# Four delta heads' Z projections at a time in attention, and the late layer norms' parameters spread by TensorE

### What does this kernel compute?

```python
def mixing_block(h, mem, w_in, ...):
    proj = h @ w_in
    ...
    gdn_qkv, gdn_z, gdn_a, gdn_b, sb_qkv, mem_q = jnp.split(proj, [o1, o2, o3, o4, o5], axis=-1)
    ...
    z = gdn_z.reshape(B, T, GDN_HEADS, HEAD_DIM).astype(f32)
    o_gdn = (rms_norm(o_gdn, gdn_norm_w) * jax.nn.silu(z)).reshape(B, T, GDN_WIDTH)
    ...
    return o @ w_out
...
        mix = mixing_block(h, mem, ...)
        h = layer_norm(DEEPNORM_ALPHA * h + mix, ln1_w[l], ln1_b[l])
        ffn = peer_ffn(h, ...)    # 8 heads x 16 experts of each token, rows of u and v gathered
        h = layer_norm(DEEPNORM_ALPHA * h + ffn, ln2_w[l], ln2_b[l])
```

### What does the change do?

The Z weights of the eight delta heads are laid out anew: a unit holds four blocks of 128 rows and the columns of four heads. They are projected in the attention stage, two units per attention head, with the own tokens standing (64 columns of their high part beside 64 of their low part) and the weights, split into high and low, moving 512 columns at a time. The two halves are folded and turned by TensorE afterwards, and the result is kept for the delta values stage, whose stream of fills loses its Z part. Some tiles are laid over others. Weight and bias of the late norms are loaded as eight rows of 512 and spread over the partitions by a matmul with a column of the identity; ScalarE copies them out of PSUM. VectorE takes over a mask from GpSimd in attention, and the order of some splits changes.

```diff
-U_SQ, U_MQ, U_SK, U_SV = range(4)
+U_SQ, U_MQ, U_SK, U_SV, U_G = range(5)
 U_Q, U_K, U_V, U_Z = range(4)
+ATT_UNITS = [(U_SQ, 0), (U_MQ, 0), (U_SK, 0), (U_G, 0), (U_SV, 0)]
+ATT_UNITS += [x for s in range(1, SH) for x in ((U_SQ, s), (U_MQ, s), (U_G, 2 * s - 1), (U_SK, s), (U_G, 2 * s), (U_SV, s))] + [(U_G, GH - 1)]
 U_MIX = U_K
-UNITS_MEM, UNITS_KEYS, UNITS_ATT, UNITS_VALUES, UNITS_OUT, UNITS_Q = 2 * MH, GH, 4 * SH, 4 * GH, DB * GH // KQ, 2 * PH
+UNITS_MEM, UNITS_KEYS, UNITS_ATT, UNITS_VALUES, UNITS_OUT, UNITS_Q = 2 * MH, GH, 6 * SH, 3 * GH, DB * GH // KQ, 2 * PH
...
-VALUE_UNITS = [(U_V, 0), (U_Q, 0), (U_Z, 0)]
-VALUE_UNITS += [x for h in range(1, GH) for x in ((U_V, h), (U_Q, h), (U_Z, h), (U_MIX, h - 1))] + [(U_MIX, GH - 1)]
+IS_SPLIT = [True] * (UNITS_MEM + UNITS_KEYS) + [u in (U_SK, U_SV) for u, _ in ATT_UNITS]
+VALUE_UNITS = [(U_V, 0), (U_Q, 0)]
+VALUE_UNITS += [x for h in range(1, GH) for x in ((U_V, h), (U_Q, h), (U_MIX, h - 1))] + [(U_MIX, GH - 1)]
...
-FILLS = [[5, 5, 5, 5, 5, 5, 5, 6, 5, 5, 5, 5, 5, 6, 5, 5, 6]] * (GH - 2)
-FILLS += [[4, 5, 5, 4, 5, 5, 4, 5, 5, 5, 4, 5, 5, 5, 4, 5, 5]]
+FILLS = [[4, 4, 4, 4, 4, 4, 4, 5, 4, 4, 4, 5, 4, 4, 5, 4, 5]] * (GH - 2)
+FILLS += [[3, 4, 4, 4, 4, 4, 3, 4, 4, 4, 4, 4, 4, 4, 3, 4, 3]]
 FILLS += [[2, 2, 2, 2, 1, 1, 1, 1, 2, 3, 3, 2, 2, 4, 4, 8, 8]]
...
+    def spread_ln1(self, pe, i, bank_n):
+
+        pe.matmul(self.bank[:, bank_n, :], self.ident[0:2 * DB, i:i + 1].to_broadcast([2 * DB, P]), self.ln1_rows[0:2 * DB, :],
+                  start=True, stop=True).then_inc(self.s_ln1_spread, 1)
+
+    def keep_ln1(self, act, i, bank_n):
+
+        act.wait_ge(self.s_ln1_spread, i + 1)
+        d = i % DB
+        act.activation(self.ln1_params()[i // DB][:, d * COLS:(d + 1) * COLS], self.bank[:, bank_n, :], ACT.Copy).then_inc(self.s_ln1, 1)
...
+        x_parts = sb("x_parts", [P, KD, 2, OWN], F32R)
+        z_rows = core.mk[:, :, :].rearrange("p (g h) t -> p g (h t)", g=2)
...
+            def project_z(j):
+
+                c, g = unit(j, U_G), j // KQ
+                pe.wait_ge(s_z_lo, j + 1)
+                pe.wait_ge(s_x_parts, 2)
+                for i in range(KQ):
+                    k, cols = KQ * (j % KQ) + i, slice(i * COLS, (i + 1) * COLS)
+                    for term, w in enumerate((z_hi(j), core.mix_lo[:, SLOT[c], :])):
+                        mm = pe.matmul(Z_GROUP_PS[g], x_parts[:, k, :, :].rearrange("p a n -> p (a n)"), w[:, cols], start=(k == 0 and term == 0),
+                                       stop=(k == KD - 1 and term == 1))
+                mm.then_inc(core.s_plain_used, 1)
+
+            def fold_z(g):
+
+                pe.wait_ge(s_z_rows, g + 1)
+                for n in range(KQ):
+                    mm = pe.matmul(Z_GROUP_PS[g][:, n * OWN:(n + 1) * OWN], z_rows[:, g, n * P:(n + 1) * P], core.both[:, 0:OWN], start=True, stop=True)
+                mm.then_inc(s_z_folded, 1)
...
+                    project_z(2 * s - 1)
+                    pe.wait_ge(s_sq, s + 1)
                     core.project_split(pe, SK_PS, unit(s, U_SK), core.act_hi, core.act_lo, (0, SPLIT_MM // 2))
                     outputs(s - 1)
+                    if s == 2:
+                        fold_z(0)
                     core.project_split(pe, SK_PS, unit(s, U_SK), core.act_hi, core.act_lo, (SPLIT_MM // 2, SPLIT_MM))
...
+                project_z(2 * s)
...
+            def split_z(j):
+                core.wait_loaded(act, unit(j, U_G))
+                core.wait_used(act, unit(j // 2, U_SV if j % 2 else U_SK))
+                act.activation(z_hi(j), core.slot(unit(j, U_G)), ACT.Copy).then_inc(s_z_hi, 1)
+
+            def take_z_rows(g):
+                core.wait_used(act, unit(KQ * g + KQ - 1, U_G))
+                act.activation(z_rows[:, g, :], Z_GROUP_PS[g], ACT.Copy).then_inc(s_z_rows, 1)
+
+            def keep_z(g):
+                act.wait_ge(s_z_folded, g + 1)
+                act.activation(core.z_t[:, KQ * g:KQ * (g + 1), :].rearrange("p h n -> p (h n)"), Z_GROUP_PS[g][:, 0:KQ * OWN], ACT.Copy).then_inc(s_z_kept, 1)
...
+            def low_z(j):
+
+                c = unit(j, U_G)
+                pool.wait_ge(s_z_hi, j + 1)
+                pool.tensor_tensor(core.mix_lo[:, SLOT[c], :], core.slot(c), z_hi(j).bitcast(F32), ALU.subtract).then_inc(s_z_lo, 1)
...
-            core.wait_used(sp, OUT0)
-            for tile, name in zip(core.ln1_params(), ("ln1_w", "ln1_b")):
-                sp.dma_start(tile, dram[name].partition_broadcast(P)).then_inc(core.s_ln1, 16)
...
+                            pe.wait_ge(core.s_ln1_rows, 32)
+                            for i in range(DB + 1):
+                                if i > 1:
+                                    pe.wait_ge(core.s_ln1, i - 1)
+                                core.spread_ln1(pe, i, SPREAD_BANK[i])
...
+                    for i, name in enumerate(("ln1_w", "ln1_b")):
+                        act.dma_start(core.ln1_rows[DB * i:DB * (i + 1), :], dram[name].rearrange("(d n) -> d n", d=DB)).then_inc(core.s_ln1_rows, 16)
                     for c in MIX_SPLIT[1:]:
                         core.split_hi(act, c)
+                    core.wait_used(act, OUT0)
+                    for i in range(DB + 1):
+                        core.keep_ln1(act, i, SPREAD_BANK[i])
...
-            for i in range(WARM):
-                pe.matmul(bank[:, 4 + LAST, 0:P], core.ident[:, :], core.ident[:, :], start=True, stop=True)
+            for i in range(DB + 1, 2 * DB):
+                core.spread_ln1(pe, i, i)
+            pe.wait_ge(core.s_ln1, 2 * DB)
...
-            core.wait_used(sp, UNITS - 1)
-            for tile, name in ((ln_w, "ln2_w"), (ln_b, "ln2_b")):
-                sp.dma_start(tile, dram[name].partition_broadcast(OWN)).then_inc(s_params, 16)
+            for i, name in enumerate(("ln2_w", "ln2_b")):
+                sp.dma_start(ln_rows[DB * i:DB * (i + 1), :], dram[name].rearrange("(d n) -> d n", d=DB)).then_inc(s_params, 16)
...
+            def spread(some):
+
+                pe.wait_ge(s_params, 32)
+                for i in some:
+                    if i >= DB:
+                        pe.wait_ge(s_kept, i - DB + 1)
+                    pe.matmul(bank[0:OWN, i % DB, :], core.ident[0:2 * DB, i:i + 1].to_broadcast([2 * DB, OWN]), ln_rows[:, :],
+                              start=True, stop=True).then_inc(s_spread, 1)
```

More of the change, by code:

```diff
@@ L808, in delta_keys @@
         in_own = slice(FIRST_OWN, T)
-        SQ0, MQ0, SK0, SV0 = (ATT0 + u for u in (U_SQ, U_MQ, U_SK, U_SV))
+        SQ0, MQ0, SK0, SV0 = (ATT0 + ATT_UNITS.index((u, 0)) for u in (U_SQ, U_MQ, U_SK, U_SV))
         TURNED_PS, BETA_PS = bank[:, 2, :], bank[:, 3, :]
@@ L1254, in sem @@
             return phase_semaphore(nc, ctx, "attention_" + name)
-        sq, sk, sv, svt = sb("sq", [P, OWN]), sb("sk", [P, T]), sb("sv", [P, T]), sb("svt", [P, TB, P])
+        sq, sk, sv, svt = sb("sq", [P, OWN]), sb("sk", [P, T]), core.low, sb("svt", [P, TB, P])
         mq = sb("mq", [P, OWN])
@@ L1268, in attention @@
         squares = sb("blocks", [P, SQUARE, SQUARE])
-        spread = sb("spread", [P, SQUARE * SQUARE // 4])
+        spread = absz[:, :, :].rearrange("p b n -> p (b n)")
+        x_parts = sb("x_parts", [P, KD, 2, OWN], F32R)
+        z_rows = core.mk[:, :, :].rearrange("p (g h) t -> p g (h t)", g=2)
+        s_x_parts, s_z_hi, s_z_lo, s_z_rows, s_z_folded, s_z_kept = (sem("z_" + n) for n in ("tokens", "high", "low", "rows_copied", "rows_folded", "kept"))
         s_blocks, s_steps, s_kept_inverses = sem("blocks_loaded"), sem("block_steps"), sem("inverses_stored")
@@ L1284, in unit @@
         def unit(s, u):
-            return ATT0 + 4 * s + u
+            return ATT0 + ATT_UNITS.index((u, s))
         own = core.act_own[:, :, PAD:PAD + OWN]
-        SQ_PS, MQ_PS = bank[:, 0, 0:OWN], bank[:, 6, M:M + OWN]
+        SQ_PS, MQ_PS = bank[:, 1, 0:OWN], bank[:, 6, M:M + OWN]
+        Z_GROUP_PS = [bank[:, b, :] for b in (0, 5)]
         SK_PS, SV_PS = bank[:, 1, :], bank[:, 2, :]
@@ L1298, in attention, with z_hi @@
         MEM, STICK = 0, 1
+        unit_v1 = VAL0 + VALUE_UNITS.index((U_V, 1))
+        def z_hi(j):
+            return core.w_hi[:, j % 2, :]
         SV_FIRST, OWN_FIRST, SV_SECOND = 3, 18, 27
@@ L1309, in _ @@
             sp.dma_start(squares.rearrange("p k i -> p (k i)"), dram["diagonals"].rearrange("h b n k i -> (h b n) (k i)")).then_inc(s_blocks, 16)
-            for c in range(ATT0 + RAW + 1, VAL0 + 2):
+            for c in range(ATT0 + RAW + 1, VAL0):
                 core.load_unit(sp, c)
@@ L1314, in _ @@
             sp.dma_start(dram["inverses"].rearrange("h b n k i -> (h b n) (k i)"), squares.rearrange("p k i -> p (k i)")).then_inc(s_kept_inverses, 16)
-            for c in range(VAL0 + 2, VAL0 + RAW):
+            for c in range(VAL0, VAL0 + RAW):
                 core.load_unit(sp, c)
@@ L1331, in turn_values @@
                 pe.wait_ge(s_prob, s + 1)
+                if s:
```

(67 more changed lines are left out.)

68 lines of the change are left out of this document (40 added, 28 removed).

### Where does the old version spend its time?

The page is one execution under the profiler, slowest core; times in us unless marked ns, Lnnn a source line. Parts: engine busy times, 40 slices in busy tenths (PEclk is TensorE's granted clock), DMA queues, the critical chain, the costliest instruction groups (busy, mean ns, idle before and its releaser), DMA issues. The chain is left out here.

```text
span 1070.3 us, 11475 instructions; the slowest of 8 cores (1061.4 to 1070.3 us)
## 1 busy us (share of the span) xinstructions
PE 815.4 (76%) x4118; PEld 585.0 (55%) x4118; DVE 668.5 (62%) x1374; ACT 269.1 (25%) x569; POOL 220.0 (21%) x228
## 2 busy tenths in 40 slices
PE   2899999999999999999998789944444433535445
PEld 2686778788888888888886569811111110101111
DVE  5955577644552246666666648665867777685565
ACT  4576455532231222222213111110111101010000
POOL 2000032210000100000000005443434253444200
PEclk9899999999999999999999899986666666667677
DMA  9816456646323066655565999999999999999994
GB/s 287 288 56 211 126 109 168 177 129 230 120 89 127 25 226 189 189 161 181 170 189 191 332 343 323 336 305 336 346 340 334 335 340 343 339 333 346 340 334 164
DMA packets 54921, 254.38 MB, mean 238 GB/s; under 512 B 15024, under 2 KB 19408, under 8 KB 26064
## 3 DMA queue, kind: packets, MB, share of 16 engines
q0 software_dynamic: 18432, 134.23, 37.0%
q1 hardware_dynamic: 24816, 110.94, 31.3%
q10 hardware_dynamic: 11616, 8.47, 4.5%
HBM read 245.74 MB, written 7.88 MB: 237 GB/s over the span
## 5 line engine op out<-in xcount | busy, mean ns | idle before, releaser
L2345 PE MATMUL bank<-w_raw,mixes 128*64 128x512 f32 x144 | 88.9, 760 | 97.2 <-ACT mixes L2390 73.0
L385 PE MATMUL bank<-act_hi,w_hi 128*128 128x512 f32 x384 | 157.9, 411 | 0.9 <-PEq L191 0.9
L385 PE MATMUL bank<-act_hi,w_lo 128*128 128x512 f32 x384 | 156.8, 408 | 0.0
L385 PE MATMUL bank<-act_lo,w_hi 128*128 128x512 f32 x384 | 156.5, 408 | 0.0
L2345 PE MATMUL bank<-act_hi_raw,mixes 128*64 128x512 f32 x112 | 78.8, 847 | 100.4 <-ACT mixes L2390 68.7
L411 PEld LDWEIGHTS bank<-act_own,w_raw 128*128 128x128 f32 x768 | 106.7, 194 | 10.0 <-ACT pre_q L1854 1.9
L2345 PEld LDWEIGHTS bank<-w_raw,mixes 128*64 128x64 f32 x144 | 23.0, 173 | 161.6 <-ACT mixes L2390 82.7
L411 PE MATMUL bank<-act_own,w_raw 128*128 128x64 f32 (+1 forms) x768 | 105.7, 270 | 1.7 <-ACT pre_q L1854 1.7
L2345 PEld LDWEIGHTS bank<-act_hi_raw,mixes 128*64 128x64 f32 x112 | 18.8, 185 | 154.6 <-issue 78.8
L385 PEld LDWEIGHTS bank<-act_hi,w_hi 128*128 128x128 f32 x384 | 72.9, 190 | 13.3 <-issue 2.2
L385 PEld LDWEIGHTS bank<-act_hi,w_lo 128*128 128x128 f32 x384 | 72.8, 189 | 13.4 <-issue 1.2
(11 more groups left out here) (372 smaller groups left out, 1479.7 us busy)
## 6 DMA issues: line engine op xcount, KB each, us to landing
w_raw<-in_w_values SPq DMA_DIRECT2D x24, 1024.0 KB, 9.0
w_raw<-in_w_att SPq DMA_DIRECT2D x16, 1024.0 KB, 8.9
w_raw<-in_w_mem_kv SPq DMA_DIRECT2D x8, 1024.0 KB, 12.4
w_raw<-in_w_keys SPq DMA_DIRECT2D x8, 1024.0 KB, 10.1
w_raw<-in_w_mix SPq DMA_DIRECT2D x8, 1024.0 KB, 6.5
w_raw<-in_w_out SPq DMA_DIRECT2D x6, 1024.0 KB, 7.4
w_raw<-in_peer_wq SPq DMA_DIRECT2D x6, 1024.0 KB, 30.0
act_lo_raw<-in_peer_wq SPq DMA_DIRECT2D x4, 1024.0 KB, 19.4
```

The costliest lines, as they stand in the source:

```text
L385: mm = pe.matmul(out, w, x, start=(m == 0), stop=(m == SPLIT_MM - 1))
L2345: mm = pe.matmul(bank[0:OWN, 4 + d, :], mixes[:, e % RING, :], cols(V_PLACES[e % V_SLOTS][0], d), start=False, stop=(e == STEPS - 1))
```

### How long did it take before?

| | before |
|---|---|
| time, median of 3 (lowest) | 1074.15 us (1072.8) |
| the profiled execution's own time | 1071.97 us |
| its span, slowest core | 1070.3 us (cores 1061.4 to 1070.3) |
| TensorE busy in the span | 815.4 us (76%) |
| VectorE / ScalarE / GpSimd busy | 668.5 / 269.1 / 220.0 us |
| transfers | 254.38 MB, mean 238 GB/s |
| software queue (the gathers) | 134.23 MB |

### Faster or slower?

Slower: a run takes 0.79% more time than it did.

| | before | changed |
|---|---|---|
| time, median | 1073.47 us (4 runs) | 1081.58 us (4 runs) |
| ratio to before, 95% interval | | 1.0079 [1.0049, 1.0109] |
| the profiled execution's own time | 1071.97 us | 1079.86 us |
| its span, slowest core | 1070.3 us (cores from 1061.4) | 1078.2 us (cores from 1064.9) |
| TensorE busy | 815.4 us | 830.9 us |

What follows compares the result with a forecast made beforehand. The prediction took TensorE to bound attention through the delta heads and transfers the expert stage. Its terms, 2 + 3 - 7 + 2 - 4 = -4 us, gave 1070 us, range 1057 to 1082.

Steps and rivals of the forecast that it cites:

- What bounds the stages: Attention to the end of the delta heads: TensorE, 49.89 of 50 us busy; expert stage: transfers, DMA share 0.99.
- Z removed from the delta heads: Delta heads: 8 x 16 plain matmuls go, at 0.107 us each, so 14 us less.
- fewer changes between kinds of matmul: Delta heads: fewer fills mean fewer changes between kinds of matmul, 4 us off.
- Z added to attention: Attention: 8 units x 8 matmuls, 15 us, and eight folds, about 1 us; plus 2 us net of the removal.
- 3 us of waits: Attention: TensorE waits for ScalarE's splits of Z units and GpSimd's low part, 3 us allowed in all.
- Norm parameters: Late norms: 3.1 MB of spread loads become a few KB, -7 us; spreads on TensorE, plus 2 us.
- -7 us of transfers: Expert stage: 3.1 MB fewer loads are 9 us of saturated DMA, of which 7 us come off the end.
- +2 us of spreads: First norm, partly in the last delta head: eight spreads at about 0.7 us each, less dropped warming matmuls.
- The strongest way to be slower: Attention: TensorE waits 3 us for GpSimd before each of eight Z units, transfer gain absorbed; 1096 us, slower by over 2% 0.04.

### Why was the prediction wrong?

**The measured outcome and its main cause.** The change made the kernel 0.8% slower (ratio 1.0079), and the main cause is the move of the Z projections out of the delta heads into attention. With that move alone, the norms as before, the kernel was 0.67% slower than before (1.0048 to 1.0087). It added 16.7 us to attention and took only 10.5 us off the delta heads, since TensorE idles there for 14.1 us where it idled for 3.5. With the norms' part alone the ratio was 1.0007, with an interval from 0.9950 to 1.0063.

**What bounds the stages.** The prediction said that TensorE sets the pace from attention to the last delta head, and transfers in the expert stage. In attention that held: leaving out half of the Z matmuls shortened its heads by 1.8 to 1.9 us each, which is the price of eight of them. In the delta heads it held only before the change: TensorE was busy 49.89 of 50 us there, and 46.67 after.

**The step that failed: Z removed from the delta heads, 14 us, and 4 us more for fewer changes between kinds of matmul, with no new wait in that stage.** The work was priced too low and the waits were left out, and the two errors partly hid each other. The price took 16 plain matmuls of a Z projection at 0.107 us each, but 0.107 us is the distance of two records, and such a projection is 32 records: 3.4 us, and 27 us for the eight. Seven of them lay from the first to the last delta head. There TensorE's work fell by 25.9 us, taken at full clock: 24.0 for the Z projections and 1.9 us for fewer changes. But its idle time rose by 10.6 us (3.5 to 14.1), and the time at half clock, 0.4 us before and 11.6 after, cost 5.6 us more. So the stretch became only 9.7 us shorter. The Z matmuls had filled places in which TensorE would have waited: it now waits 0.8 us for a step of VectorE's recurrence and 0.8 us for a low part in nearly every head, and 2.9 us in the last one of the stretch. Without this idle time and half clock, 16.2 us, the stages would have added up to some 11 us less than before, an estimate from the sum below.

That the Z move is what slows the kernel is shown by the two halves of the change run alone. That the fills had covered these waits is read from the traces; no run put other work in their place. So is the link from the waits to the clock: 10 of the 11.6 us at half clock lie in the first and last heads of the stretch, next to waits of 2.9 to 6.5 us, while in the heads with the 0.8 us waits alone the clock fell in 4 of 40. A head in which it did took 28.1 us for 26.5. The Trainium skill, in TensorE: Matmul & The Clock Gate under "A second HAM failure mode: psum-queue depth-cycling", describes a kernel in which short idle times between groups of matmuls make the clock swing between its levels and cost throughput; that kernel idles for another reason. The trace agrees with this picture in those 4 heads, where the clock fell some 2.5 us behind a wait of 0.8 us.

**Z added to attention: forecast 15 + 1 us and 3 us of waits.** Attention grew by 17.1 us, and as the first delta head's Z, 3.4 us at full clock, had been projected within it, some 20.5 us were put there, where 19 were forecast. That the sum is near is partly luck: the work is as priced (16.7 us), but TensorE waits 6.2 us more and not 3, while 2.2 us came back since only 3.9 us of its work ran at half clock there and not 8.3. Only 1.9 us of the waits are for GpSimd's low part, to which I had put all of them down; 4.4 us (3.0 to 6.5 over the cores) stand at the end of the stage, where the first head's Z had been projected, until ScalarE has made the squares of the first head's queries. With GpSimd's operation cut to a quarter the kernel was about as slow (1.0067).

**A load that moved back.** With the load of the second attention head's key unit put first, attention took 1.8 us less on the mean of the cores and the kernel came out at a ratio of 1.0015, with an interval from 0.9965 to 1.0064. That unit had moved from seventh in the ring's order to ninth, behind the wait for stored blocks, and ScalarE, which works in order, waited 3.8 to 7.3 us in front of its split. Where it waited longest, on four cores, TensorE stood 1.3 to 1.8 us for the next Z unit, and these four were the slowest of the changed kernel.

**Norm parameters: forecast -7 us of transfers and +2 us of spreads.** The expert stage became 6.0 us shorter, near the forecast, but not as forecast. Of the 3.1 MB that went, the first norm's 2 MB gave nothing: with that norm put back beside the Z move the expert stage stayed at 402.2 us, the first gather came 4.2 us earlier after the start of attention, and the ratio was 1.0031. The transfers were full up to the first gather before, and are 0.28 busy over the last 20 us ahead of it in the changed kernel, so bytes saved in front of that gap only widen it. What the stage gained is what it had to move behind the first gather: 136.1 MB before and 134.4 MB after (means of the cores). 1.0 MB of this is the second norm's, and 0.7 MB landed ahead of the gather with the Z move alone.

The spreads cost 3.4 us up to the first gather (2.0 and 1.4), and 4.1 us by the kernel with the first norm put back, not 2. I had priced one at 0.7 us, and the five in the last delta head took 6.9 us on core 4:

```profile
618.85 0.43 PE L1916 MATMUL bank<-v_new,qk_t 128*64 128x128 f32 x2
619.21 1.98 PE L296 MATMUL bank<-ln_rows,ident 8*128 8x512 f32 x4
621.36 4.77 PE L296 MATMUL bank<-ln_rows,ident 8*128 8x512 f32 x6 [0.17 <-ACT w_hi_raw L303]
626.06 0.79 PE L1803 MATMUL bank<-act_hi,o_parts 128*128 128x512 f32 x1
```

Two records make one spread: 1.0 us at full clock, and 1.6 us at half, for the granted clock was halved at 622.1 us, in the second row of spreads. They fill a hole, though: without them TensorE waits there,

```profile
PE bank L1715 <- DVE act_lo L370: 3.9, 1, 3.9
```

as the kernel before shows on core 0, so the stretch from the last head to the fold grew by 2.8 us only (36.7 for 33.9), and the clock falls at this place with and without them.

**The sum.** 17.1 - 9.7 + 2.0 + 1.4 - 6.0 is +4.8 us on the mean core, against a forecast of -4. Of the 8.8 us between them, 4.9 are the Z taken out (13.1 with the first head's 3.4, for 18), 1.5 the Z put into attention (20.5 for 19), and 2.4 the norms (-2.6 for -5). The slowest core, which is what is timed, fell further behind. From the start of attention to the first gather the slowest took 437.4 us, for 423.5 before, and 432.4 us with the key unit's load put first. The strongest way to be slower, three microseconds of waiting before each Z unit, was not what happened: these waits are 1.1 to 2.9 us in all.

### What carries over to other kernels?

When work moves between two stages that are both bound by the same engine, the gain is the difference of two nearly equal sums, so price both ends to a microsecond and ask what the work was covering where it was: fills between the steps of a recurrence are not free to take away. When a price is read from a row, check how many records one matmul of the program makes; here it was two. A stage that leaves its engine no idle time also has a full clock to lose; here new idle time was paid for twice, in waits and in clock. When a unit is put into a ring, look up whose load moves back behind a wait, and count saved bytes only where the transfers have no gap ahead of them.

### What did the runs show of the hardware that was not expected?

VectorE's operation on the absolute value of the scores (128x256, both inputs in SBUF) took 0.43 us before and 3.5 to 4.65 us after, where GpSimd's low part runs beside it. The changed kernel, core 2 (duration ns min/median/max):

```profile
L1584 DVE SCALAR_TENSOR_TENSOR absz<-z x4: 3482/4510/4647, 233.1 to 355.6; 128x256 f32<-128x256 f32 x4
...
L1624 POOL TENSOR_TENSOR w_lo_in_place<-w_raw,w_hi x8: 4513/4588/4697, 231.6 to 372.6; 128x2048 fp32r<-128x2048 f32 x8
```

With GpSimd working on a quarter of the columns, the same core:

```profile
L1584 DVE SCALAR_TENSOR_TENSOR absz<-z x4: 425/1196/1331, 230.7 to 348.2; 128x256 f32<-128x256 f32 x4
```

The longest of each last as long as GpSimd's operation does (4.5 to 4.7 us, and 1.3 to 1.4 us for the quarter), as one that is blocked and not one that shares. The Trainium skill says so in SBUF — State Buffer under "SBUF: two separate sides": the port pair that the two engines share is taken for a whole instruction, and a VectorE operation with two SBUF inputs is blocked by a GpSimd one that reads SBUF. These rows agree. In the later attention heads it cost nothing: they took 40.6 and 39.7 us with the full low part and with a quarter of it.

The granted clock of TensorE fell within back-to-back matmuls that use 8 of the 128 rows, as in the spreads above: the engine was busy from 619.21 us on with a gap of 0.17 us, and in the row that starts at 621.36 us the same operation took 0.8 us for 0.5. With the norms' part alone there was no gap over 0.1 us in the spreads, and the clock fell during them or within 2 us behind them on all eight cores, 5.0 to 7.8 us after the last wait (1.5 us long) had ended. No run shows whether that wait has a part in it.
